# The last unit of an output projection in two parts, and the last tile's normalised rows made later, in a one-core encoder step

## The chip, the cores and the metric

The kernel runs on 1 core of a Trainium2 chip. The metric is the time of one execution on the device, in microseconds (us); the fewer the better. It is written instruction by instruction for each engine (TensorE, called PE in the rows; VectorE, DVE; ScalarE, ACT; GpSimd, POOL; and SyncE, SP, which only issues transfers). Each engine works through its own list in order, and the engines meet only at semaphores.

## The reference, cut to what matters

One step of an encoder layer over 640 tokens (512 of a prompt and 8 x 16 of running streams), 1024 wide. The change touches only what stands between the merged branches and the experts:

```
x = x + merged @ w_out                       # the output projection, 640 x 1024 x 1024
xn = rmsnorm(x, norm2_g)
g_logits = xn @ w_group + b_group            # 4 groups
e_logits = xn @ w_router + b_router          # 16 experts, 4 in a group
g_sel = argmax(g_logits)                     # one group for each token
top_v, top_i = top_k(e_logits of g_sel, 2)   # two experts in it
for e in range(16):                          # experts: w1, w3 (1024 x 512), w2 (512 x 1024)
    h = silu(xn @ w1[e]) * (xn @ w3[e])
    y += combine[:, e] * (h @ w2[e])
y = rmsnorm(x + y, final_norm_g)
```

## The kernel before

The 640 tokens are five tiles of 128 rows, t = 0 to 4. The output projection is cut into ten units of (tile, half of the 1024 columns): units 0 to 4 are the left halves of tiles 0 to 4, units 5 to 9 the right halves. A unit is 24 matmuls into one PSUM bank: for each of eight k, high x high, high x low and low x high parts of a split product. When a unit is done, DVE adds it to the residual x2 (line 1913). After a tile's right half, PE turns that tile (`turn(t)`, line 1706, eight transposes into banks 4 and 5), DVE and ACT copy the two halves of the turned tile into x2T (lines 1930 and 1838), and PE multiplies it with the router's weights (`route(t)`, line 1714, eight products of 20 columns, each recorded as two matmuls). ACT makes the sum of squares of each half (line 1831) and the root (lines 1843 and 1846). DVE makes the inverse root (line 1934) and the normalised rows of the tile (`NORM`, line 1937) in one of two buffers xn2, and SP stores them to a scratch tensor in HBM (line 1623).

Only when the last tile has been routed can DVE choose: from line 1903's `lg` on, a chain of small operations finds the group and the two experts of each token, counts them, and builds the lists of tokens in blocks of 64. PE helps with prefix sums (lines 1742 to 1747) and with products that turn one-hot rows into token numbers (lines 1752 and 1762). POOL then gathers the rows of block 0 from the scratch tensor (line 1659), PE turns them (line 1771), and the loop over blocks begins: up-projection (line 1780, 16 recorded matmuls for each half of k), then the transposes of the hidden rows (1788), then down-projection (1799). The weights of the experts come through three buffers, 6 MB for an expert: w1 and w3 in two halves (`load13`, line 1491, 1 MB for each transfer of a full half of one of the two matrices), and w2 (`load2`, line 1496, 2 MB).

What sets the order around the change is written out by hand: `PE_ORDER` for PE and `DVE_ORDER` for DVE (lines 1553 to 1557), the loop of ACT over tiles (squares, roots, copy; for the last tile the copy comes before the roots), and the code of SP, whose queue is in order: the first expert's `load13` at 699 us, then the five stores of xn2, each waiting for its rows, then a wait for all ten units, then `load2(0, 0)`, the second expert's `load13(1, 1, 0)` and `load13(1, 1, 1)`, and behind a wait for the first gather the rest.

Of the kernel before, what the change touches and what calls it, by code (L numbers as in the profile page):

```python
# [11 lines left out]
ALU = mybir.AluOpType  # L12
AX = mybir.AxisListType

P = 128
D = 1024
KT = D // P
# [1402 lines left out]
def build_rest(nc, A, O, v):  # L1420
# [74 lines left out]
    def load2(eng, e, buf):  # L1495
# [54 lines left out]
    gl_ready, ge_ready, ranks_done, oh_ready = sem("gl_ready"), sem("ge_ready"), sem("ranks_done"), sem("oh_ready")  # L1550
    hot_ready, inv_done, dve4, act4 = sem("hot_ready"), sem("inv_done"), sem("dve4"), sem("act4")
    TURN, ROUTE = "turn", "route"
    PE_ORDER = [0, 1, 2, 3, 4, 5, 6, (TURN, 0), 7, (ROUTE, 0), (TURN, 1), 8, (ROUTE, 1), (TURN, 2), 9,
                (ROUTE, 2), (TURN, 3), (ROUTE, 3), (TURN, 4), (ROUTE, 4)]
    NORM, COPY, SPLIT, GAINED = "norm", "copy", "split", "gained"
    DVE_ORDER = [0, 1, (SPLIT, 0), (SPLIT, 1), 2, (SPLIT, 2), (SPLIT, 3), (GAINED, 0), 3, 4, 5, 6, (COPY, 0), 7, (NORM, 0),
                 (COPY, 1), 8, (NORM, 1), (COPY, 2), (NORM, 2), 9, (COPY, 3), (NORM, 3), (COPY, 4), (NORM, 4)]

    tables, fast_ready, fast_done = sem("tables"), sem("fast_ready"), sem("fast_done")
    gf_in, y_stored = sem("gf_in"), sem("y_stored")  # L1560
# [33 lines left out]

    assert NBUF == 3 and (NE - 1) % NBUF == 0

    if True:
        @block.sync
        def _(sp_):
            def load_x2(t):  # L1600
                sp_.dma_start(x2[:, t, :], xp[:, t, :] if t < NQ else xs).then_inc(x2_in[t], 16)

            sp_.wait_ge(gate_done, ALL_GATES)
            for t in range(2, TT):
                load_x2(t)
            sp_.wait_ge(st_stored, 64)
            sp_.wait_ge(y_zeroed, ZEROED)
            load_x2(0)
            sp_.wait_ge(branch_done, ALL_BRANCHES)
            sp_.dma_start(wo_raw[1][:, :, :], w_out[:, :, OH:]).then_inc(wo_in, 16)  # L1610
            sp_.dma_start(g2[:, :], A["norm2_g"].to_broadcast([P, D])).then_inc(r_in, 16)
            sp_.dma_start(late_k[:, :], A["shape_constants"][:, NK:NK4]).then_inc(r_in, 16)
            sp_.dma_start(wr[:, :, 0:NG], A["w_group"][0].rearrange("(k p) n -> p k n", p=P)).then_inc(r_in, 16)
            sp_.dma_start(wr[:, :, NG:], A["w_router"][0].rearrange("(k p) n -> p k n", p=P)).then_inc(r_in, 16)
            sp_.dma_start(rb[:, 0:NG], A["b_group"].to_broadcast([P, NG])).then_inc(r_in, 16)
            sp_.dma_start(rb[:, NG:], A["b_router"].to_broadcast([P, NE])).then_inc(r_in, 16)
            sp_.wait_ge(merged, KT)
            load_x2(1)
            load13(sp_, 0, 0, 0)
            load13(sp_, 0, 0, 1)  # L1620
            for t in range(TT):
                sp_.wait_ge(xn2_ready, t + 1)
                sp_.dma_start(xn2_d[t * P:(t + 1) * P, :], xn2[t % 2][:, :]).then_inc(xn2_stored[t % 2], 16)
            sp_.wait_ge(mo_done, len(OUT_UNITS))
            load2(sp_, 0, 0)
            load13(sp_, 1, 1, 0)
            load13(sp_, 1, 1, 1)
            sp_.wait_ge(xg_in, 16)
            load2(sp_, 1, 1)
            for half in range(2):  # L1630
                load13(sp_, NBUF - 1, NBUF - 1, half)
            load2(sp_, NBUF - 1, NBUF - 1)
            sp_.wait_ge(xn2_stored[0], 48)
            sp_.wait_ge(xn2_stored[1], 32)
            sp_.wait_ge(tables, 1)

            def refill(e, buf):

                b = sp_.value_load(ovp[0:1, bass.ds(e - (NBUF - 1), 1)], min_val=0, max_val=OVMAX) + (e - (NBUF - 1))
                x = sp_.value_load(turn_of[0:1, bass.ds(e, 1)], min_val=0, max_val=NE - 1)  # L1640
                for half in range(2):
                    sp_.wait_ge(up_done[half], b)
                    load13(sp_, x, buf, half)
                sp_.wait_ge(down_done, b + CREDIT)
                load2(sp_, x, buf)

            with sp_.Fori(0, (NE - 1) // NBUF - 1) as i:
                for buf in range(NBUF):
                    refill(i * 3 + (NBUF + buf), buf)
            refill(NE - 1, 0)  # L1650
            sp_.dma_start(gf[:, :], A["final_norm_g"].rearrange("(o d) -> o d", o=1).to_broadcast([P, D])) \
                .then_inc(gf_in, 16)
# [41 lines left out]
        def _(pe):  # L1694
# [21 lines left out]
                mm.then_inc(rt_done, 1)  # L1716

            for item in PE_ORDER:
                if isinstance(item, tuple):
                    (turn if item[0] == TURN else route)(item[1])  # L1720
                    continue
                u, (t, half) = item, OUT_UNITS[item]
                if t == 0:
                    pe.wait_ge(wo_low, 4 * (half + 1))
                if u >= 4:
                    pe.wait_ge(x2_ready, u - 3)
                elif u >= 2:
                    pe.wait_ge(branch_out, ALL_BRANCHES)
                else:
                    pe.wait_ge(tanh_out, ALL_GATES)  # L1730
                ts = slice(t * P, (t + 1) * P)
                for k in range(KT):
                    if u == 0:
                        pe.wait_ge(ml_ready, k + 1)
                    out = bank[u % 4][:, :]
                    nc.tensor.matmul(out, mh[:, k, ts], wo_hi[half][:, k, :], start=(k == 0), stop=False)
                    nc.tensor.matmul(out, mh[:, k, ts], wo_lo[half][:, k, :], start=False, stop=False)
                    mm = nc.tensor.matmul(out, ml[:, k, ts], wo_hi[half][:, k, :], start=False, stop=(k == KT - 1))
                mm.then_inc(mo_done, 1)

            pe.wait_ge(oh_ready, 1)
            nc.tensor.matmul(bank[7][:, 0:TT * NE], cst[:, K_UPTO:K_UPTO + P], both[:, :, :].rearrange("p e t -> p (e t)"),
# [83 lines left out]
        def _(act):  # L1826
# [25 lines left out]
            for t in range(TT):  # L1852
                squares_of(t, 1)
                if t == TT - 1:
                    copied(t)
                roots(t)
                if t < TT - 1:
                    copied(t)
            act.wait_ge(gl_ready, 1)
            nc.scalar.activation(sm[:, :, 5:10], sm[:, :, 0:5], ACT.Exp).then_inc(ge_ready, 1)  # L1860

# [27 lines left out]
        def _(dve):  # L1889
# [12 lines left out]
            def tt(out, a, b, op):  # L1902
                chain(nc.vector.tensor_tensor(out, a, b, op))

            nc.vector.memset(nblk[:, 0:1], 1.0)
            for item in DVE_ORDER:
                if not isinstance(item, tuple):
                    u, (t, half) = item, OUT_UNITS[item]
                    s = slice(half * 512, (half + 1) * 512)
                    dve.wait_ge(x2_in[t], 16)  # L1910
                    dve.wait_ge(mo_done, u + 1)

                    nc.vector.scalar_tensor_tensor(x2[:, t, s], bank[u % 4][:, :], 0.5, x2[:, t, s],
                                                   ALU.mult, ALU.add).then_inc(x2_ready, 1)
                    continue
                kind, t = item
                if kind == SPLIT:
                    low_of_out(dve, 1, t)
                    continue
                if kind == GAINED:  # L1920
                    dve.wait_ge(r_in, 96)
                    nc.vector.tensor_tensor(wr[:, :, :], wr[:, :, :],
                                            pcol[:, :, R_N2:R_N2 + 1].to_broadcast([P, KT, NG + NE]),
                                            ALU.mult).then_inc(wr_ready, 1)
                    continue
                if kind == COPY:
                    dve.wait_ge(x2t_done, 2 * t + 1)
                    if t >= 1:
                        dve.wait_ge(rt_done, t)
                    nc.vector.tensor_copy(x2T[:, 0:4, :].rearrange("p k q -> p (k q)"), bank[4][:, :]) \  # L1930
                        .then_inc(x2t_dve, 1)
                    continue
                dve.wait_ge(root4, t + 1)
                chain(nc.vector.reciprocal(ss4[:, 2, t:t + 1], ss4[:, 3, t:t + 1]))
                if t >= 2:
                    dve.wait_ge(xn2_stored[t % 2], 16 * (t // 2))
                nc.vector.scalar_tensor_tensor(xn2[t % 2][:, :], x2[:, t, :], ss4[:, 2, t:t + 1], g2[:, :],
                                               ALU.mult, ALU.mult).then_inc(xn2_ready, 1)
            dve.wait_ge(rt_done, TT)
            tt(lg[:, :, :], bank[6][:, 0:TT * 32].rearrange("p (t c) -> p t c", c=32)[:, :, 0:NG + NE],  # L1940
               ss4[:, 2, :].rearrange("p (t o) -> p t o", o=1).to_broadcast([P, TT, NG + NE]), ALU.mult)
# [25 lines left out]
            for i in range(2):  # L1967
# [7 lines left out]
            nc.vector.tensor_tensor_scan(upto[:, :, :].rearrange("p e t -> p (e t)"), keep,  # L1975
                                         both[:, :, :].rearrange("p e t -> p (e t)"), 0.0, ALU.mult, ALU.add) \
                .then_inc(oh_ready, 1)
            tt(gap[:, :, :], top2[:, :, 1:], top1[:, :, 1:], ALU.subtract)
            tt(gap[:, :, :], gap[:, :, :], ghot, ALU.mult)
            nc.vector.tensor_reduce(sm[:, :, 4:5], gap[:, :, :], AX.X, ALU.add)  # L1980
# [200 lines left out]
```

## Time and profile before

| | us |
|---|---|
| median of 3 runs | 1140.92 (1139.84 to 1141.46) |
| the profiled execution, its own time | 1136.79 |
| its span | 1135.0 |
| PE busy | 1058.1 (93%) |
| DVE busy | 513.2 (45%) |
| ACT busy | 274.4 (24%) |
| POOL busy | 454.6 (40%) |

The span is what the profiler covers, from the first to the last instruction; 1.8 us of the execution's time lie around it. Starts of instructions are counted from the start of the span. The busy shares are means over stages with different limits, so what the change can do is read from the stretch between 740 and 800 us, where it acts, and from what follows it.

### The profile page before, as it was taken

To read this page: it belongs to the slowest core of one execution; us is meant where nothing else is said; L and a number is where in the kernel's file an instruction comes from. 1 tells how busy PE (TensorE), PEld (TensorE's weight loads), DVE (VectorE), ACT (ScalarE), POOL (GpSimd) and SP (SyncE) were. 2 spreads that over 40 slices of the span, in tenths; PEclk is the share of its full clock that TensorE was granted. 3 is DMA by queue.
4 is the path that set the end of the run, shared out by engine and by line. 5 is a ranking of instruction groups with operands and counts; after the bars stand their busy time and mean duration, and the time that the engine had idled before them with its cause. 6 is when DMAs were issued, how large, how long until landed. Compare 5 with 4: busy or idle time off the path is not lost. (4 is left out here: it accounts for less than half of the span.)

```text
span 1135.0 us, 19516 instructions
## 1 busy us (share of the span) xinstructions
PE 1058.1 (93%) x6992; PEld 789.3 (70%) x6993; DVE 513.2 (45%) x999; ACT 274.4 (24%) x597; POOL 454.6 (40%) x644
## 2 busy tenths in 40 slices
PE   6999999999999999999999999986999999999960
PEld 5888888888888888999999998873333333333320
DVE  4457686777778786950041234245111111111116
ACT  5215252433424252530021122220000000000002
POOL 5466283728273655867788820001010101010013
PEclk9999999999999999999999999987999999999995
DMA  7364342433424242142236216139994894899967
GB/s 225 101 159 116 82 136 77 120 102 95 122 75 121 75 124 74 56 131 75 75 99 226 81 66 207 74 122 388 398 394 155 297 396 158 299 399 394 399 238 277
DMA packets 187756, 204.47 MB, mean 180 GB/s; under 512 B 11160, under 2 KB 134936, under 8 KB 187688
## 3 DMA queue, kind: packets, MB, share of 16 engines
q1 hardware_dynamic: 172344, 177.31, 46.9%
q10 hardware_dynamic: 11584, 13.37, 3.6%
q0 software_dynamic: 3760, 12.85, 3.1%
q8 instruction: 47, 0.77, 0.3%
q14 instruction: 21, 0.17, 0.0%
HBM read 180.37 MB, written 22.95 MB: 179 GB/s over the span
## 5 line engine op out<-in xcount | busy, mean ns | idle before, releaser
L203 POOL TENSOR_TENSOR wh<-raw,zcol 128x256 fp32r<-128x256 f32 x280 | 191.9, 685 | 219.1 <-DMA raw<-in_w_in 163.5
L206 POOL TENSOR_TENSOR wl<-raw,wh 128x256 fp32r<-128x256 f32 x280 | 222.6, 795 | 22.0
L1780 PE MATMUL bank<-w,g 128*64 128x512 f32 x704 | 160.3, 598 | 4.5 <-DMA w<-in_w 2.6
L646 PE MATMUL bank<-xh,wh 128*128 128x320 f32 x448 | 142.6, 318 | 0.0
L647 PE MATMUL bank<-xl,wh 128*128 128x320 f32 x448 | 138.5, 309 | 0.0
L648 PE MATMUL bank<-xh,wl 128*128 128x320 f32 x448 | 138.5, 309 | 0.0
L1780 PEld LDWEIGHTS bank<-w,g 128*64 128x64 f32 x704 | 48.7, 137 | 96.7 <-issue 92.7
L1681 POOL TENSOR_TENSOR xn<-xn 128x1 f32<-128x1 f32 x27 | 5.2, 193 | 270.3 <-DVE idx L1894 268.0
L646 PE MATMUL bank<-wh,xh 128*128 128x256 f32 x320 | 93.6, 292 | 0.9 <-POOL wl L206 0.9
L646 PEld LDWEIGHTS bank<-xh,wh 128*128 128x128 f32 x448 | 84.1, 188 | 11.6 <-issue 11.5
L647 PE MATMUL bank<-wl,xh 128*128 128x256 f32 x320 | 90.3, 282 | 0.0
L648 PE MATMUL bank<-wh,xl 128*128 128x256 f32 x320 | 90.2, 282 | 0.0
L647 PEld LDWEIGHTS bank<-xl,wh 128*128 128x128 f32 x448 | 84.2, 188 | 0.2 <-issue 0.2
L648 PEld LDWEIGHTS bank<-xh,wl 128*128 128x128 f32 x448 | 84.2, 188 | 0.0
L1799 PE MATMUL bank<-w,xn 128*64 128x512 f32 x352 | 80.4, 598 | 0.6 <-ACT xn L1866 0.6
L2060 DVE COPY xn<-bank 128x256 f32<-128x256 f32 x27 | 11.5, 424 | 153.3 <-PE bank L1788 153.3
L867 PE MATMUL bank<-bh,wh 128*128 128x320 f32 x256 | 79.1, 309 | 0.0
L868 PE MATMUL bank<-bl,wh 128*128 128x320 f32 x256 | 79.0, 309 | 0.0
L869 PE MATMUL bank<-bh,wl 128*128 128x320 f32 x256 | 79.0, 309 | 0.0
L1900 DVE COPY g<-bank 128x512 f32<-128x512 f32 x28 | 19.4, 692 | 107.4 <-PE bank L1771 107.4
L646 PEld LDWEIGHTS bank<-wh,xh 128*128 128x128 f32 x320 | 61.2, 191 | 8.7 <-issue 6.8
L647 PEld LDWEIGHTS bank<-wl,xh 128*128 128x128 f32 x320 | 61.2, 191 | 0.0
(300 smaller groups left out, 1949.8 us busy)
## 6 DMA issues: line engine op xcount, KB each, us to landing
w<-in_w SPq DMA_DIRECT2D x44, 1024.0 KB, 15.2
raw<-in_w_in SPq DMA_DIRECT2D x54, 512.0 KB, 4.2
w<-in_w SPq DMA_DIRECT2D x11, 2048.0 KB, 15.2
late<-in_w SPq DMA_DIRECT2D x10, 1024.0 KB
on<-in_w SPq DMA_DIRECT2D x5, 2048.0 KB, 17.0
kc<-in_cache_k SPq DMA_DIRECT2D x8, 1024.0 KB, 7.0
vc<-in_cache_v SPq DMA_DIRECT2D x8, 1024.0 KB, 6.3
late<-in_w SPq DMA_DIRECT2D x10, 768.0 KB, 13.6
```

Of the source, the lines that this page charges most:

```text
L203: nc.gpsimd.tensor_tensor(wh[:, k, j, :], r[:, k, :], zcol[:, 0:1].rearrange("p (a b) -> p a b", a=1) .to_broadcast([P, KT // PIECES, P]), ...
L206: ins = nc.gpsimd.tensor_tensor(wl[:, k, j, :], r[:, k, :], wh[:, k, j, :].bitcast(F32), ALU.subtract)
L646: nc.tensor.matmul(out, ah, bh, start=(k == 0), stop=False)
L647: nc.tensor.matmul(out, ah, bl, start=False, stop=False)
L648: mm = nc.tensor.matmul(out, al, bh, start=False, stop=(k == len(pairs) - 1))
L867: nc.tensor.matmul(out, wh[:, k, j, :], bh[:, k, c], start=(k == 0), stop=False)
L868: nc.tensor.matmul(out, wh[:, k, j, :], bl[:, k, c], start=False, stop=False)
L869: mm = nc.tensor.matmul(out, wl[:, k, j, :], bh[:, k, c], start=False, stop=(k == KT - 1))
L1780: mm = nc.tensor.matmul(UPB[j * SLOT:(j + 1) * SLOT, :], xe[:, c, half * SLOT:(half + 1) * SLOT], up_rows(buf, k, k + 1)[:, 0, :, j * HF:( ...
L1799: mm = nc.tensor.matmul(DNB[x * SLOT:(x + 1) * SLOT, :], hT[:, c, j * SLOT:(j + 1) * SLOT], w2b[buf][:, k, x * HD:(x + 1) * HD], start=(k ...
L1900: nc.vector.tensor_copy(xe[:, :, :].rearrange("p c q -> p (c q)"), TOKB[:, :]).then_inc(xe_ready, 1)
L2060: nc.vector.tensor_copy(hT[:, :, :].rearrange("p c q -> p (c q)"), HIDB[:, 0:2 * P]).then_inc(ht_ready, 1)
```

## The change

Three things move; no arithmetic changes.

1. Unit 9 (the right half of tile 4) is issued in two parts, k = 0 to 3 and k = 4 to 7, of 12 matmuls each. `route(2)` and `turn(3)` come between the parts.
2. DVE adds unit 9 to x2 after COPY 3 and NORM 3 rather than before them. NORM 4 is split: the inverse root stays ahead of the choice, and the normalised rows are made in the middle of the choice, behind the prefix scan. Their store is issued from ACT's queue, ahead of its Exp, rather than from SP's.
3. `load13(1, 1, 0)`, two transfers of 1 MB, is issued on SP as soon as unit 4 is done, ahead of the stores, rather than after unit 9.

```diff
-    PE_ORDER = [0, 1, 2, 3, 4, 5, 6, (TURN, 0), 7, (ROUTE, 0), (TURN, 1), 8, (ROUTE, 1), (TURN, 2), 9,
-                (ROUTE, 2), (TURN, 3), (ROUTE, 3), (TURN, 4), (ROUTE, 4)]
+    PE_ORDER = [0, 1, 2, 3, 4, 5, 6, (TURN, 0), 7, (ROUTE, 0), (TURN, 1), 8, (ROUTE, 1), (TURN, 2), (PART, 9, 0, 4),
+                (ROUTE, 2), (TURN, 3), (PART, 9, 4, KT), (ROUTE, 3), (TURN, 4), (ROUTE, 4)]
...
-                 (COPY, 1), 8, (NORM, 1), (COPY, 2), (NORM, 2), 9, (COPY, 3), (NORM, 3), (COPY, 4), (NORM, 4)]
+                 (COPY, 1), 8, (NORM, 1), (COPY, 2), (NORM, 2), (COPY, 3), (NORM, 3), 9, (COPY, 4)]
...
+    def store_normed(eng, t):
+        eng.wait_ge(xn2_ready, t + 1)
+        eng.dma_start(xn2_d[t * P:(t + 1) * P, :], xn2[t % 2][:, :]).then_inc(xn2_stored[t % 2], 16)
...
-            for t in range(TT):
-                sp_.wait_ge(xn2_ready, t + 1)
-                sp_.dma_start(xn2_d[t * P:(t + 1) * P, :], xn2[t % 2][:, :]).then_inc(xn2_stored[t % 2], 16)
+            sp_.wait_ge(mo_done, TT)
+            load13(sp_, 1, 1, 0)
+            for t in range(TT - 1):
+                store_normed(sp_, t)
             sp_.wait_ge(mo_done, len(OUT_UNITS))
             load2(sp_, 0, 0)
-            load13(sp_, 1, 1, 0)
             load13(sp_, 1, 1, 1)
...
-                for k in range(KT):
+                for k in range(k0, k1):
...
-                mm.then_inc(mo_done, 1)
+                if k1 == KT:
+                    mm.then_inc(mo_done, 1)
...
+            store_normed(act, TT - 1)
             act.wait_ge(gl_ready, 1)
...
+            inverse_root(TT - 1)
             dve.wait_ge(rt_done, TT)
...
                 .then_inc(oh_ready, 1)
+            normed(TT - 1)
             tt(gap[:, :, :], top2[:, :, 1:], top1[:, :, 1:], ALU.subtract)
```

On PE, from the last three matmuls of unit 9 to the first instruction of the choice, the kernel before has (wo_high and wo_low are the split projection weights, mh and ml the split merged rows; the row with 20 columns is a router, the one from `cst,x` a turn):

```order
L1736 MATMUL bank<-wo_high_62,mh 128x512
L1737 MATMUL bank<-wo_low_60,mh 128x512
L1738 MATMUL bank<-wo_high_62,ml 128x512
L1714 MATMUL bank<-wr,x2T 128x20 [waits x2t_act,x2t_dve,wr_ready]
L1714 MATMUL bank<-wr,x2T 128x20 x7
L1706 MATMUL bank<-cst,x 128x128 [waits x2t_act,x2t_dve,x2_ready]
L1706 MATMUL bank<-cst,x 128x128 x7
L1714 MATMUL bank<-wr,x2T 128x20 [waits x2t_act,x2t_dve,wr_ready]
L1714 MATMUL bank<-wr,x2T 128x20 x7
L1706 MATMUL bank<-cst,x 128x128 [waits x2t_act,x2t_dve,x2_ready]
L1706 MATMUL bank<-cst,x 128x128 x7
L1714 MATMUL bank<-wr,x2T 128x20 [waits x2t_act,x2t_dve,wr_ready]
```

The changed kernel has, from the end of unit 9's second part on:

```order
L1743 MATMUL bank<-wo_high_62,mh 128x512
L1744 MATMUL bank<-wo_low_60,mh 128x512
L1745 MATMUL bank<-wo_high_62,ml 128x512
L1720 MATMUL bank<-wr,x2T 128x20 [waits x2t_act,x2t_dve,wr_ready]
L1720 MATMUL bank<-wr,x2T 128x20 x7
L1712 MATMUL bank<-cst,x 128x128 [waits x2t_act,x2t_dve,x2_ready]
L1712 MATMUL bank<-cst,x 128x128 x7
L1720 MATMUL bank<-wr,x2T 128x20 [waits x2t_act,x2t_dve,wr_ready]
L1720 MATMUL bank<-wr,x2T 128x20 x7
L1750 MATMUL bank<-both,cst 128x80 [waits oh_ready]
```

One router and one turn (of tiles 2 and 3) have left the stretch behind the projection; they stand 12 matmuls earlier.

On DVE the changed kernel has, at the prefix scan in the middle of the choice (`upto`; `place` is the first operation that needs PE's sums):

```order
L1988 TENSOR_TENSOR both<-oh 128x5x16 [waits dve4]
L1991 SCALAR_TENSOR_TENSOR upto<-late_k,both 128x80 [waits oh_ready]
L1921 SCALAR_TENSOR_TENSOR xn_0<-x,ss,g 128x1024 [waits xn2_stored0]
L1912 TENSOR_TENSOR gap<-top 128x20
L1912 TENSOR_TENSOR gap<-gap,hot 128x20 [waits dve4]
L1997 TENSOR_REDUCE sm<-gap 128x5 [waits dve4]
L1998 TENSOR_TENSOR sm<-lg,top 128x5x4
L2003 SCALAR_TENSOR_TENSOR place<-both,bank 128x5 [waits dve4,ranks_done]
```

The row of `xn_0` is new at this place; before, it stood ahead of the choice.

On SP the difference between the two kernels, from the first expert's first weights on, is:

```order
 L1491 DMA w_0<-in_w 128x4x512 x4
-L1623 DMA xn_scratch<-xn_0 128x1024 [waits xn2_ready]
-L1623 DMA xn_scratch<-xn_1 128x1024 [waits xn2_ready]
-L1623 DMA xn_scratch<-xn_0 128x1024 [waits xn2_ready]
-L1623 DMA xn_scratch<-xn_1 128x1024 [waits xn2_ready]
-L1623 DMA xn_scratch<-xn_0 128x1024 [waits xn2_ready]
+L1491 DMA w_1<-in_w 128x4x512 [waits mo_done]
+L1491 DMA w_1<-in_w 128x4x512
+L1601 DMA xn_scratch<-xn_0 128x1024 [waits xn2_ready]
+L1601 DMA xn_scratch<-xn_1 128x1024 [waits xn2_ready]
+L1601 DMA xn_scratch<-xn_0 128x1024 [waits xn2_ready]
+L1601 DMA xn_scratch<-xn_1 128x1024 [waits xn2_ready]
```

Two weight transfers have moved ahead of the stores, and four of the five stores are left.

## Rows read from the trace of the kernel before

**Rows 1.** Windows: stretch, length, busy of each engine, granted PE clock, DMA share, GB/s

```profile
716.00:736.00 20.00, 20.00 (x101) 16.67 (x100) 4.19 (x7) 5.11 (x12) 0.00 (x0) 1.00 0.00 1
761.00:777.00 16.00, 5.97 (x34) 4.15 (x34) 11.68 (x44) 0.23 (x1) 1.22 (x2) 0.50 0.99 354
791.00:1100.00 309.00, 305.02 (x1422) 102.48 (x1422) 50.92 (x133) 26.09 (x53) 31.15 (x54) 1.00 0.87 327
```

**Rows 2.** Waits of PE in the block loop: total, times, longest

```profile
PE bank L1780 <- DMA w<-in_w: 2.6, 1, 2.6
```

**Rows 3.** Timeline of PE, unit 9 to the last router: start, duration, instruction, idle before

```profile
744.05 1.07 PE L1706 MATMUL bank<-cst,x 128*128 128x128 f32 x8
744.88 0.48 PE L1736 MATMUL bank<-wo_high,mh 128*128 128x512 f32 x1
...
750.52 1.86 PE L1714 MATMUL bank<-wr,x2T 128*128 128x20 f32 x16
752.22 1.07 PE L1706 MATMUL bank<-cst,x 128*128 128x128 f32 x8
754.07 2.06 PE L1714 MATMUL bank<-wr,x2T 128*128 128x20 f32 x16 [0.78 <-ACT x2T L1838]
755.97 1.95 PE L1706 MATMUL bank<-cst,x 128*128 128x128 f32 x8
758.69 3.58 PE L1714 MATMUL bank<-wr,x2T 128*128 128x20 f32 x16 [0.78 <-ACT x2T L1838]
```

**Rows 4.** Window of half a microsecond, PE alone: length, PE busy, granted clock, DMA

```profile
755.50:756.00 0.50, 0.50 (x6) 0.73 0.42 172
```

**Rows 5.** Timeline of DVE, from the last unit's addition to the token lists

```profile
750.80 0.69 DVE L1913 SCALAR_TENSOR_TENSOR x<-bank,x 128x512 f32<-128x512 f32 x1 [3.99 <-PE bank L1738]
...
759.29 1.28 DVE L1937 SCALAR_TENSOR_TENSOR xn<-x,ss,g 128x1024 f32<-128x1024 f32 x1
762.31 0.26 DVE L1903 TENSOR_TENSOR lg<-bank,ss 128x100 f32<-128x100 f32 x1 [1.73 <-PE bank L1714]
...
767.16 0.15 DVE L1903 TENSOR_TENSOR gap<-top 128x20 f32<-128x20 f32 x1
...
768.44 0.16 DVE L1986 SCALAR_TENSOR_TENSOR place<-both,bank 128x5 f32<-128x5 f32 x1 [0.62 <-PE bank L1747]
...
778.58 0.36 DVE L2035 TENSOR_TENSOR at_block<-at_block,cst 128x190 f32<-128x190 f32 x1
779.39 0.69 DVE L1900 COPY g<-bank 128x512 f32<-128x512 f32 x1 [0.46 <-PE bank L1771]
...
781.70 0.26 DVE L2050 TENSOR_SCALAR idxt<-bank,cst 128x38 f32<-128x38 f32 x1
```

**Rows 6.** Timeline of PE, from the first gathered rows to block 1

```profile
778.24 1.12 PE L1771 MATMUL bank<-cst,xg 128*128 128x128 f32 x4 [5.82 <-DMA xg<-xn_scratch,idx]
779.28 2.36 PE L1762 MATMUL bank<-at_block,at_place 128*64 128x38 f32 x40
781.44 7.85 PE L1780 MATMUL bank<-w,g 128*64 128x512 f32 x32
789.22 0.66 PE L1771 MATMUL bank<-cst,xg 128*128 128x128 f32 x4
791.78 3.65 PE L1780 MATMUL bank<-w,g 128*64 128x512 f32 x16 [1.90 <-DVE g L2070]
```

**Rows 7.** Timeline of POOL, the first two gathers

```profile
771.67 1.11 POOL L1659 DMA_INDIRECT xg<-xn_scratch,idx  x1 [111.32 <-DVE idx L1996]
...
782.94 0.95 POOL L1675 DMA_INDIRECT xg<-xn_scratch,idx  x1 [10.04 <-DVE idx L1894]
```

**Rows 8.** Timeline of SP's queue, an issue late in the block loop

```profile
1008.05 12.65 SPq L1491 DMA_DIRECT2D w<-in_w  x4
```

**Rows 9.** Time to landing of the last store, issued at 760.6

```profile
xn_scratch<-xn SPq DMA_DIRECT2D x1, 512.0 KB, 3.2
```

**Rows 10.** Time to landing of all 28 gathers of line 1675

```profile
DMA to landing us min/median/max: 3.2/6.1/7.8
```

More of the change, by code:

```diff
@@ L1552, in build_rest @@
     TURN, ROUTE = "turn", "route"
-    PE_ORDER = [0, 1, 2, 3, 4, 5, 6, (TURN, 0), 7, (ROUTE, 0), (TURN, 1), 8, (ROUTE, 1), (TURN, 2), 9,
-                (ROUTE, 2), (TURN, 3), (ROUTE, 3), (TURN, 4), (ROUTE, 4)]
+    PART = "part"
+    PE_ORDER = [0, 1, 2, 3, 4, 5, 6, (TURN, 0), 7, (ROUTE, 0), (TURN, 1), 8, (ROUTE, 1), (TURN, 2), (PART, 9, 0, 4),
+                (ROUTE, 2), (TURN, 3), (PART, 9, 4, KT), (ROUTE, 3), (TURN, 4), (ROUTE, 4)]
     NORM, COPY, SPLIT, GAINED = "norm", "copy", "split", "gained"
     DVE_ORDER = [0, 1, (SPLIT, 0), (SPLIT, 1), 2, (SPLIT, 2), (SPLIT, 3), (GAINED, 0), 3, 4, 5, 6, (COPY, 0), 7, (NORM, 0),
-                 (COPY, 1), 8, (NORM, 1), (COPY, 2), (NORM, 2), 9, (COPY, 3), (NORM, 3), (COPY, 4), (NORM, 4)]
+                 (COPY, 1), 8, (NORM, 1), (COPY, 2), (NORM, 2), (COPY, 3), (NORM, 3), 9, (COPY, 4)]
     tables, fast_ready, fast_done = sem("tables"), sem("fast_ready"), sem("fast_done")
@@ L1718, in _ @@
             for item in PE_ORDER:
-                if isinstance(item, tuple):
+                if isinstance(item, tuple) and item[0] != PART:
                     (turn if item[0] == TURN else route)(item[1])
                     continue
-                u, (t, half) = item, OUT_UNITS[item]
+                u, k0, k1 = item[1:] if isinstance(item, tuple) else (item, 0, KT)
+                t, half = OUT_UNITS[u]
                 if t == 0:
@@ L1903, in tt, with inverse_root, normed @@
                 chain(nc.vector.tensor_tensor(out, a, b, op))
+            def inverse_root(t):
+                dve.wait_ge(root4, t + 1)
+                chain(nc.vector.reciprocal(ss4[:, 2, t:t + 1], ss4[:, 3, t:t + 1]))
+            def normed(t):
+                if t >= 2:
+                    dve.wait_ge(xn2_stored[t % 2], 16 * (t // 2))
+                nc.vector.scalar_tensor_tensor(xn2[t % 2][:, :], x2[:, t, :], ss4[:, 2, t:t + 1], g2[:, :],
+                                               ALU.mult, ALU.mult).then_inc(xn2_ready, 1)
             nc.vector.memset(nblk[:, 0:1], 1.0)
@@ L1932, in _ @@
                     continue
[L1933 to L1938, printed above, removed]
+                inverse_root(t)
+                normed(t)
+            inverse_root(TT - 1)
             dve.wait_ge(rt_done, TT)
```

## The prediction, made before the changed kernel was run

> **What bounds the kernel now.** I read the windows first. In the block loop, from 791 to 1100 us, PE is busy 305 of 309 us at full clock, while the DMA engines are busy 0.87 of it; only one wait of PE for weights, 2.6 us, stands in that stretch [rows 1, 2]. So that loop is PE's, and it ends later or earlier by what its start moves. Ahead of it lies a hole: from 761 to 777 us PE is busy 6 of 16 us at half the clock (1.2 GHz), while DVE is busy 11.7 us with the choice of experts [rows 1]. There the time is set by a chain: last unit of the projection, routers and turns of the last tiles, choice, gather, block 0.
>
> I read that chain from PE's timeline. I call E the moment at which the projection ends, 750.52. Behind it PE still has three routers and two turns in a row: router 2 at E, turn 3 at E+1.70, router 3 at E+3.55, turn 4 at E+5.45, router 4 at E+8.17, and that one lasts 3.58 us [rows 3]. DVE begins the choice (`lg`) at 762.31, E+11.79 [rows 5]. Two idle spells of 0.78 us are waits for ACT's copy of the turned tile. The rest of the delay is clock: it fell from 2.4 to 1.2 GHz at about 755.8, in the window that shows 0.73, that is 5.2 to 5.3 us after the projection's last matmul [rows 4]. Router 2 took 1.86 us before it fell, router 4 took 3.58 after [rows 3].
>
> **Part 1, unit 9 in two.** The same matmuls are issued, so what counts is which waits and half-clock times go. A turn at full clock takes 0.83 us to the next start (744.05 to 744.88), a router 1.70 (750.52 to 752.22), and a turn followed by its own router 1.85, copies included (752.22 to 754.07) [rows 3].
> - Between turn 3 and router 3 there were 1.85 us instead of 0.83. Now the 12 matmuls of the second part, 2.8 us (half of 750.52 less 744.88), stand there and cover the copies: 1.02 us saved. If they did not cover, those 1.02 would stay.
> - Router 3 took 1.90 us to the next start, its end at the lower clock; now 1.70: 0.20 saved.
> - Turn 4 to router 4 took 2.72 us at half clock; now 1.85, since the new E' is followed by only 1.70 us of router before it: 0.87 saved.
> - Router 4 took 3.58 us; at full clock 1.86: 1.72 at most. Turn 4 would start at E'+1.70 and router 4 at E'+3.55, to end at E'+5.4. If the clock again falls 5.25 us behind the last projection matmul, it is slower only at its very end, by 0.15. If it falls before E'+3.55, the 1.72 are lost whole. I take 0.4 as the loss, nearer to the row, because the fall of one execution need not be that of the next.
> - One more change from turns back to projection matmuls: the first after a turn lasts 0.48 rather than 0.39 [rows 3], so 0.09 lost.
>
> Sum: 1.02 + 0.20 + 0.87 + 1.72 - 0.09 = 3.72 saved at most, 3.32 taken, 2.0 at worst. Turn 4 needs unit 9 added to x2: that ended at E+0.97 before [rows 5], against E'+1.70 for the turn, if DVE is free. It is: COPY 3 and NORM 3 (about 2.1 us: a copy of 0.69, a small inverse root and 1.28 [rows 5]) now follow turn 3 by 0.7 us and are over about 1 us before E'. Were they not, turn 4 would wait for them. The inverse root of tile 4 depends on turn 4's copies as before and is due by E'+5.0 at the latest (NORM 4 stood 3.3 us behind turn 4's start, and that at half clock [rows 3, 5]), ahead of `lg`.
>
> A rule of the Trainium skill bears here ("TensorE: Matmul & The Clock Gate", What's actually happening: throttled by default, "activity releases the throttle", an idle array falls back to half). The trace agrees on the two levels, 1.00 and 0.50; but the clock fell with a pause of only 0.78 us behind it, so small matmuls after it did not hold it. Taken as a rule on idleness alone it would leave router 4 at full clock, and the sum would be 3.6 instead of 3.2.
>
> **Part 2, normalised rows behind the scan.** Before, NORM 4 (1.28 us) lay in DVE's wait for router 4 and cost nothing [rows 5]. Now it stands between the scan and `gap`. There the cover is the 0.62 us for which DVE waited for PE's sums before `place` [rows 5]: 1.28 - 0.62 gives +0.65, and everything from `place` to the token lists is that much later against `lg`. Behind it on DVE is queued the whole choice, and PE and POOL wait for it. With nothing hidden it would be 1.28.
>
> The store follows the rows: `lg`+4.85 (767.16 - 762.31) + 1.28 = `lg`+6.1 in place of 760.6. It lands some 3.2 us later [rows 9], at `lg`+9.4. The gather of block 0 was issued at `lg`+9.36 [rows 7] and will be at `lg`+10.0 by the line above. So the store is hidden, by 0.6 us. ACT has nothing else due: its Exp waits for DVE, and the result is used only after block 0's lists.
>
> **Part 3, weights of expert 1.** The 2 MB go to a stretch in which the DMA engines moved nothing (716 to 736: 1 GB/s) [rows 1]; cost nil, and they are landed before the first store at 736. SP's remaining 4 MB start at E' instead of behind the last store, issued at 760.6 [rows 9], and at 354 GB/s [rows 1] need 11.8 us, until about 765. Then the engines stand idle until the first gather lands, which SP waits for. So the gather of block 0 finds them free: 3.2 us, the shortest of all gathers, instead of 6.5 (778.24 - 771.67) [rows 7, 10]. Block 0's rows are there at `lg`+13.2, long before the first token list. PE then turns them early, and the first half of the 40 products (line 1762) runs behind the first list. Before, turn and products (1.04 + 2.16 us) all stood behind the gather's landing [rows 6]. Now only the second half, 1.1 us, stands behind the last `at_block`.
>
> What I can keep of this is bounded by the second gather. Let H be the end of the lists (778.94 before, that is 778.58 + 0.36). Before, up-projection began at H+2.50 and ended at H+10.28, just when the second gather landed; now it would begin at H+1.15 and end near H+8.9, but the second gather is issued only after DVE's copy and six small operations. That chain ran from 779.39 and loses its 0.45 us start delay and about 0.1 of wait at 781.70 [rows 5], so the gather lands at H+9.7 instead of H+10.3. Gain 0.53, not 1.35. The start of the up-projection ran at half clock; a later rise can cost up to the 0.8 us of margin and then a little more, which I count in the range only.
>
> The store now leaves from ACT rather than SP. By the Trainium skill ("DMA: Bandwidth & Descriptors", Issuing engines are not separate DMA queues) that buys no bandwidth, as all run on the same 16 engines. The trace agrees as far as it goes: the last store, with SP's weights right behind it, landed in 3.2 us [rows 9]. By the page ACT's store is delayed by weights still moving, which is the third rival below.
>
> **The sum.** 3.32 - 0.65 + 0.53 = 3.2 us earlier at block 1 (791.78 before). From there PE carries it to the end. The one weight wait goes with it too: SP's issue at 1008.05 begins after a pause of SP [rows 8], so the loads before that wait are themselves timed by PE. Against the profiled execution: 1136.8 - 3.2 = 1133.6. That execution lies 4.1 us below the median of the runs shown, so against the median: 1140.9 - 3.2 = 1137.7.
>
> **Rivals.**
> - *Router 4 at half clock.* The clock falls before E'+3.55. For it: the low activity begins at E', and the level already fell during such work. Against it: 5.25 us in the trace. Gain 3.72 - 1.72 - 0.65 + 0.53 = 1.9, time 1139.0; with turn 4 slow too (0.87) gain 1.0, time 1139.9.
> - *Given back in the loop.* If the weights near the end came at a time of their own, the 2.6 us wait would grow by 3.2 and the end would not move: 1140.9. For it: the DMA engines are 0.87 busy. Against it: SP's pause before 1008 [rows 8].
> - *Store and first gather late.* The one that ends on the other side. The store is now issued while expert 1's weights may still be moving, and the gather behind it. If both took as long as the slowest gather, 7.8 us, the rows would be there at `lg`+6.1+7.8+7.8 = `lg`+21.7 instead of `lg`+15.9 (778.24 - 762.31). Turn and products follow with 3.2 us, and the second gather behind them; block 1 would be 2.5 us later than before: 1143.4. It decides from 13.1 us for the two together; I expect 6.4, since the weights should be done by 765 and the store is issued at about 764.8.
> - *The split does not do what it says*, because turn 4 waits for DVE: part of 3.3 goes, at most 1 us, inside the range.
>
> **How the numbers follow.** Forecast mechanism 0.66, gain 2.3 to 4.1 (worst, 0.8 less by the margins above; best, full clock and an earlier rise): 1136.8 to 1138.6. Half clock 0.20, given back 0.09, late store 0.05. The range leaves out the last two and half of the tail of the second, and adds what three runs scatter (about 0.8): 1136.2 to 1139.7. A difference of 0.2%, 2.3 us, is about what a measurement of this kernel tells from no change. The forecast's gain is above it but for some 3 in 100; half clock falls under it nearly always, and so does given back: faster 0.64, same 0.31, slower 0.05.
>
> **What would show it.** In the profile after: no idle before router 3; router 4 of about 1.9 to 2.3 us; `lg` near 758.9; `place` waiting for nothing; the first gather landing in about 3.3 us and DMA idle ahead of it; block 1 near 788.6; the end near 1131.8. I am wrong if router 4 takes 3.6 us, if the wait for the second gather in front of block 1 grows above 1 us, or if the loop from block 1 to the end is longer than before.

## The result, and the profile after

Over 11 runs of each on the same chips the changed kernel takes 1135.17 us (1131.56 to 1137.91) and the kernel before 1137.92 (1135.87 to 1141.46). The ratio is 0.9975, its 95% interval 0.9963 to 0.9987, that is 1.5 to 4.2 us saved. Timed again later in another set, against 35 runs of the kernel before, it gave 0.9982 (0.9964 to 1.0000). So the change is a small gain, near the edge of what this measurement can tell. The 1140.92 us that stood ahead of the prediction were the median of three runs, and lay 3.0 above the median of eleven.

The profiled execution of the changed kernel has a span of 1134.8 us and a time of 1136.58, nearly those of before (1135.0 and 1136.79). Where it won and where it lost is read in two stretches. First PE behind the projection (start, duration, instruction, idle before); these rows answer [rows 3] and [rows 6]:

```profile
743.19 0.48 PE L1743 MATMUL bank<-wo_high,mh 128*128 128x512 f32 x1
...
746.05 1.85 PE L1720 MATMUL bank<-wr,x2T 128*128 128x20 f32 x16
747.75 1.07 PE L1712 MATMUL bank<-cst,x 128*128 128x128 f32 x8
748.58 0.48 PE L1743 MATMUL bank<-wo_high,mh 128*128 128x512 f32 x1
...
751.45 1.86 PE L1720 MATMUL bank<-wr,x2T 128*128 128x20 f32 x16
753.15 1.07 PE L1712 MATMUL bank<-cst,x 128*128 128x128 f32 x8
755.00 2.94 PE L1720 MATMUL bank<-wr,x2T 128*128 128x20 f32 x16 [0.78 <-ACT x2T L1846]
...
771.71 1.11 PE L1779 MATMUL bank<-cst,xg 128*128 128x128 f32 x4 [2.82 <-DMA xg<-xn_scratch,idx]
774.40 2.36 PE L1770 MATMUL bank<-at_block,at_place 128*64 128x38 f32 x40 [1.58 <-DVE at_block L2052]
776.55 8.57 PE L1788 MATMUL bank<-w,g 128*64 128x512 f32 x32
785.34 0.66 PE L1779 MATMUL bank<-cst,xg 128*128 128x128 f32 x4 [0.22 <-DMA xg<-xn_scratch,idx]
787.93 3.65 PE L1788 MATMUL bank<-w,g 128*64 128x512 f32 x16 [1.94 <-DVE g L2087]
```

Router 3 follows the second part at once, with no wait; router 4 starts 3.55 us behind the projection's end E' (751.45) and takes 2.94 us. From unit 9's first matmul to block 1's first up-projection matmul it is 44.74 us (787.93 - 743.19), against 46.90 before (791.78 - 744.88): 2.16 saved. I call this the stretch. (Unit 9 itself began 1.7 us earlier; that came from ahead of the change.)

DVE in the same execution, to compare with [rows 5]: the choice (from `lg` on) starts at 758.05, the last tile's rows stand behind the scan, and `place` no longer waits for PE.

```profile
758.05 0.26 DVE L1912 TENSOR_TENSOR lg<-bank,ss 128x100 f32<-128x100 f32 x1 [2.48 <-PE bank L1720]
...
762.89 1.26 DVE L1921 SCALAR_TENSOR_TENSOR xn<-x,ss,g 128x1024 f32<-128x1024 f32 x1
764.07 0.17 DVE L1912 TENSOR_TENSOR gap<-top 128x20 f32<-128x20 f32 x1
...
764.91 0.16 DVE L2003 SCALAR_TENSOR_TENSOR place<-both,bank 128x5 f32<-128x5 f32 x1 [0.16 <-DVE sm L1998]
...
775.04 0.36 DVE L2052 TENSOR_TENSOR at_block<-at_block,cst 128x190 f32<-128x190 f32 x1
```

The windows, as in [rows 1]: the moved 2 MB fill part of the stretch that was empty, and between SP's weights and the first gather the DMA engines are nearly idle (share 0.29 from 764 to 772).

```profile
716.00:736.00 20.00, 20.00 (x105) 16.85 (x104) 4.72 (x7) 5.76 (x14) 0.00 (x0) 1.00 0.32 112
751.00:764.00 13.00, 7.49 (x49) 7.07 (x47) 6.98 (x21) 1.80 (x5) 0.00 (x0) 0.68 0.97 359
764.00:772.00 8.00, 3.66 (x25) 1.97 (x26) 6.11 (x23) 1.51 (x2) 1.22 (x2) 0.50 0.29 105
```

From block 1 to the end it took 346.87 us against 343.22, that is 3.65 longer, and this is why the two profiled executions look alike. The place is the wait for the last expert's weights. After:

```profile
1077.33 3.65 PE L1788 MATMUL bank<-w,g 128*64 128x512 f32 x16 [0.23 <-DMA w<-in_w]
...
1084.18 6.63 PE L1788 MATMUL bank<-w,g 128*64 128x512 f32 x16 [2.83 <-DMA w<-in_w]
```

Before:

```profile
1087.65 3.65 PE L1780 MATMUL bank<-w,g 128*64 128x512 f32 x16 [2.57 <-DMA w<-in_w]
```

The waits grew by 0.49 us (0.23 + 2.83 against 2.57). Behind the wait the 16 matmuls took 6.63 us instead of 3.65: the clock had fallen to its lower level during the wait, as the granted clock (third value from the end) of two windows shows. That is 2.98 us.

```profile
1082.00:1084.00 2.00, 0.00 (x0) 0.00 (x0) 0.00 (x0) 0.00 (x0) 0.00 (x0) 0.85 1.05 413
1084.00:1086.00 2.00, 1.82 (x6) 0.59 (x8) 0.00 (x0) 0.00 (x0) 0.00 (x0) 0.50 1.03 418
```

The experiments tell whether this belongs to the change.

### The profile page after: what moved, and what is told of

It is laid out like the page before. It is cut to its first block and busy times, and to the rows that moved or that the text cites. A ratio compares the mean times of both kernels' runs of the same rounds, so it can differ in the third digit from the quotient of the medians.

```text
span 1134.8 us, 19516 instructions
## 1 busy us (share of the span) xinstructions
PE 1058.4 (93%) x6992; PEld 787.1 (69%) x6993; DVE 512.1 (45%) x999; ACT 274.4 (24%) x597; POOL 454.8 (40%) x644
## 5 line engine op out<-in xcount | busy, mean ns | idle before, releaser
L1788 PE MATMUL bank<-w,g 128*64 128x512 f32 x704 | 164.0, 609 | 5.0 <-DMA w<-in_w 3.1
```

Source lines behind the costliest of these rows:

```text
L1788: mm = nc.tensor.matmul(UPB[j * SLOT:(j + 1) * SLOT, :], xe[:, c, half * SLOT:(half + 1) * SLOT], up_rows(buf, k, k + 1)[:, 0, :, j * HF:( ...
```

## The experiments

Every kernel was also profiled, so the stretch can be read apart from the rest. H is the end of the token lists, E' (or E) the end of the projection.

**Part 1 alone.** PE's order and the place of unit 9 on DVE as in the changed kernel; the rest as before.

```diff
-                 (COPY, 1), 8, (NORM, 1), (COPY, 2), (NORM, 2), (COPY, 3), (NORM, 3), 9, (COPY, 4)]
+                 (COPY, 1), 8, (NORM, 1), (COPY, 2), (NORM, 2), (COPY, 3), (NORM, 3), 9, (COPY, 4), (NORM, 4)]
...
-            sp_.wait_ge(mo_done, TT)
-            load13(sp_, 1, 1, 0)
-            for t in range(TT - 1):
+            for t in range(TT):
                 store_normed(sp_, t)
             sp_.wait_ge(mo_done, len(OUT_UNITS))
             load2(sp_, 0, 0)
+            load13(sp_, 1, 1, 0)
             load13(sp_, 1, 1, 1)
...
-            store_normed(act, TT - 1)
...
-            inverse_root(TT - 1)
             dve.wait_ge(rt_done, TT)
...
-            normed(TT - 1)
```

> Part 1 alone: unit 9 in two parts, but the last tile's rows made ahead of the choice and stored from SP, and expert 1's weights at their old place. I measure the stretch from unit 9's first matmul to block 1's first up-projection matmul: 46.9 us in the kernel before, 44.7 in the changed one. My theory: the split gives the whole saving, the other two parts take 0.7 us on DVE and give about 0.4 back at the first gather. So here the choice (from lg to the end of the token lists) is 16.6 us again, not 17.35, the first gather takes 6 to 7 us because 6 MB of weights start behind the store, and the stretch is 44.3 us if router 4 takes 2.9 us (43.3 with router 4 at 1.9, 45.0 at 3.6). Rival: the early store-free SP queue is needed for the gain; then the first gather holds back block 0 and the stretch is above 45.5. Time against the kernel before: -2.6 us (ratio 0.9977).

Measured: ratio 0.9976 (0.9960 to 0.9992), stretch 44.53 us (743.26 to 787.79) with router 4 at 3.04.

```profile
743.26 0.48 PE L1742 MATMUL bank<-wo_high,mh 128*128 128x512 f32 x1
...
755.08 3.04 PE L1719 MATMUL bank<-wr,x2T 128*128 128x20 f32 x16 [0.78 <-ACT x2T L1845]
...
773.79 1.12 PE L1778 MATMUL bank<-cst,xg 128*128 128x128 f32 x4 [5.52 <-DMA xg<-xn_scratch,idx]
...
776.99 8.33 PE L1787 MATMUL bank<-w,g 128*64 128x512 f32 x32
...
787.79 3.65 PE L1787 MATMUL bank<-w,g 128*64 128x512 f32 x16 [1.88 <-DVE g L2083]
```

The choice took 16.63 us, and the first gather 6.28 (767.51 to 773.79, as [rows 7] and [rows 6] had 6.57). The split alone gives what the whole change gives; the other two parts together are worth nothing measurable.

**Part 2 alone.** PE's order and the place of unit 9 on DVE as before, weights as before, the rows behind the scan and stored from ACT.

```diff
-                (ROUTE, 2), (TURN, 3), (PART, 9, 4, KT), (ROUTE, 3), (TURN, 4), (ROUTE, 4)]
+                (ROUTE, 2), (TURN, 3), (ROUTE, 3), (TURN, 4), (ROUTE, 4)]
...
-                 (COPY, 1), 8, (NORM, 1), (COPY, 2), (NORM, 2), (COPY, 3), (NORM, 3), 9, (COPY, 4)]
+                 (COPY, 1), 8, (NORM, 1), (COPY, 2), (NORM, 2), 9, (COPY, 3), (NORM, 3), (COPY, 4)]
...
-            sp_.wait_ge(mo_done, TT)
-            load13(sp_, 1, 1, 0)
             for t in range(TT - 1):
...
             load2(sp_, 0, 0)
+            load13(sp_, 1, 1, 0)
```

> Part 2 alone: unit 9 whole as before, weights of expert 1 behind unit 9 as before, only the last tile's rows made behind the scan and stored from ACT. My theory: DVE's choice takes 17.35 us instead of 16.6, but SP no longer waits for the last rows, so its 6 MB start some 10 us earlier, are done before the first gather, and that gather takes about 3.4 us instead of 6.5. Net: the stretch from unit 9's first matmul to block 1 is 47.3 us against 46.9 before, that is the time +0.4 us, no measurable change. Rival: the rows behind the scan cost their whole 1.28 us and the freed queue gives nothing; then the stretch is 48.2.

Measured: ratio 1.0009 (0.9994 to 1.0024), stretch 48.81 us, 1.91 more than the 46.90 before. Of this, 0.77 is clock ahead of the choice (`lg` at 18.20 behind unit 9's first matmul, against 17.43), 0.74 is the longer choice (17.37 against 16.63), and 0.78 is the length of block 0's up-projection (8.63 us against 7.85), which goes by the clock too: in the second trace of the kernel before it is 8.90. Against these, the up-projection began 0.44 us sooner behind H (H+2.06 against H+2.50). Without the two clock terms the stretch is 47.3 us, as expected, but not quite by the way expected: the gather did land in 3.5 us, yet it was issued at `lg`+12.7, against `lg`+10.1 in the changed kernel. The next run shows the same thing in the changed kernel's order.

**Part 3 undone.** The changed kernel with expert 1's first weights at their old place.

```diff
-            sp_.wait_ge(mo_done, TT)
-            load13(sp_, 1, 1, 0)
             for t in range(TT - 1):
                 store_normed(sp_, t)
             sp_.wait_ge(mo_done, len(OUT_UNITS))
             load2(sp_, 0, 0)
+            load13(sp_, 1, 1, 0)
             load13(sp_, 1, 1, 1)
```

> The changed kernel with part 3 undone: expert 1's first 2 MB are loaded behind unit 9 again, so 6 MB start there in place of 4. My theory: 6 MB at 385 GB/s need 16.3 us from 0.2 us behind the end of the projection, and the first gather is issued 16.7 us behind it, so it is still free or nearly so (3.5 to 4.5 us) and the stretch stays at 44.7 us, same time as the changed kernel. Rival: the early load is what frees the DMA engines; then the first gather takes 6 to 7 us, turn and 40 products stand behind it, and the stretch is 46.0 us.

Measured: ratio 0.9988 (0.9971 to 1.0004), stretch 46.50 us, 1.76 over the changed kernel's. Of this, 0.59 is router 4 at half clock nearly throughout (3.54 us), and 1.17 is behind `lg`. The up-projection of block 0 began at H+1.99 rather than H+1.15; it also took 9.22 us against 8.57, which is clock, so of the 1.17 some 0.5 us is the late start and the rest clock. My theory was wrong here, and the rival only half right. The first gather itself was quick, 3.5 us, but POOL could not issue it. POOL's timeline in this kernel, where the wait ends on the store of the rows, not on DVE's index:

```profile
775.34 1.11 POOL L1664 DMA_INDIRECT xg<-xn_scratch,idx  x1 [112.64 <-DMA xn_scratch<-xn]
```

and in the changed kernel:

```profile
768.14 1.11 POOL L1665 DMA_INDIRECT xg<-xn_scratch,idx  x1 [109.47 <-DVE idx L2013]
```

The time to landing of ACT's store is 6.2 us with part 3 undone, and 2.6 in the changed kernel (kernel with part 3 undone first):

```profile
xn_scratch<-xn ACTq DMA_DIRECT2D x1, 512.0 KB, 6.2
```

```profile
xn_scratch<-xn ACTq DMA_DIRECT2D x1, 512.0 KB, 2.6
```

With 6 MB behind unit 9 the weights were still moving when the store was issued (768.83; from 766 to 770 the DMA engines moved 385 GB/s); with 4 MB they were done, or nearly (store issued at 764.18; 225 GB/s from 764 to 766). So part 3 has a use: it pays for what part 2 would otherwise cost. That is the mechanism of the late-store rival of the prediction, kept off by the early load; store and gather together took 9.7 us here, still under the 13.1 from which that rival would have decided. It also is the rule quoted there from the Trainium skill ("DMA: Bandwidth & Descriptors", Issuing engines are not separate DMA queues): transfers issued by different engines run on the same 16 DMA engines and interleave. The trace agrees, with ACT's store at 6.2 us beside SP's weights and 2.6 us behind them.

**The rows ahead of the choice again.** The changed kernel, with NORM 4 back in DVE's wait for router 4, still stored from ACT.

```diff
             inverse_root(TT - 1)
+            normed(TT - 1)
             dve.wait_ge(rt_done, TT)
...
-            normed(TT - 1)
             tt(gap[:, :, :], top2[:, :, 1:], top1[:, :, 1:], ALU.subtract)
```

> The changed kernel with one thing undone: the last tile's rows are made ahead of the choice again, in DVE's wait for router 4, but are still stored from ACT. My theory: the rows cost nothing there, lg starts as in the changed kernel (8.0 us after the last part... that is about 6.6 us behind the projection's end at router 4 = 2.9 us), the choice takes 16.6 us instead of 17.35, the first gather still takes about 3.5 us, and the stretch is 44.0 us against 44.7: 0.7 us faster than the changed kernel. Rival: the rows hold up lg or their store, now among 4 MB of weights, lands so late that the first gather waits; then the stretch is 44.7 or more.

Measured: ratio 0.9973 (0.9957 to 0.9989), stretch 44.14 us though router 4 ran at half clock throughout (3.57). From `lg` to block 1 it was 28.71 us against 29.88 in the changed kernel: 0.74 on the choice (H at `lg`+16.61 rather than `lg`+17.35), the rest from the second gather and the up-projection. DVE shows the rows made and DVE idle again before `lg`:

```profile
757.74 1.29 DVE L1921 SCALAR_TENSOR_TENSOR xn<-x,ss,g 128x1024 f32<-128x1024 f32 x1
760.75 0.26 DVE L1912 TENSOR_TENSOR lg<-bank,ss 128x100 f32<-128x100 f32 x1 [1.73 <-PE bank L1720]
```

The store, now issued at 759.05 among SP's 4 MB, took 8.1 us, as the rival feared:

```profile
xn_scratch<-xn ACTq DMA_DIRECT2D x1, 512.0 KB, 8.1
```

But it was issued 11 us ahead of the gather (770.10), so it was hidden. How early the store is issued matters here, not only what it meets. So making the rows behind the scan costs 0.7 us and has no return of its own. In the runs' times this is inside the scatter; in the trace it is plain. Against the split alone, the same stretch from `lg` is 0.92 us shorter (28.71 against 29.63): with the last store off SP's queue and the early load, the first gather lands in 3.6 us rather than 6.3. So these two, which were not tried apart, give something once the rows stand ahead of the choice; in the runs' times that too is inside the scatter (0.9973 against 0.9976).

**Block 1's row numbers first.** The kernel above, with `idxt` and `indices(1)` moved right behind `tokens_out(0)`.

```diff
             tokens_out(0)
+            dve.wait_ge(inv_done, 1)
+            chain(nc.vector.tensor_scalar(idxt[:, :], bank[4][:, 0:NROWS], cst[:, K_PIECE:K_PIECE + 1], None, ALU.add))
+            indices(1)
             tt(larger[:, :, :], at_turn[:, :, :],
...
-            dve.wait_ge(inv_done, 1)
-            chain(nc.vector.tensor_scalar(idxt[:, :], bank[4][:, 0:NROWS], cst[:, K_PIECE:K_PIECE + 1], None, ALU.add))
-            indices(1)
             dve.wait_ge(ge_ready, 1)
```

> A version meant to beat both: the last tile's rows ahead of the choice (as in the run before), and the row numbers of block 1 made right behind the copy of block 0's turned rows, ahead of six small table operations of DVE. The second gather is then issued about 0.5 us earlier against the end H of the token lists (H+2.75 in place of H+3.24), and lands at about H+9.1 in place of H+9.56. My theory: from lg to block 1 it takes 28.3 us, against 28.7 without this and 29.9 in the changed kernel. Rival: the up-projection of block 0 is what block 1 waits for (it ends at H+8.9 to H+9.7, by the clock), and then nothing is gained: 28.7.

> The same kernel without the filler, traced again beside it. By either theory 5.5 to 7.2 us from the projection's end to lg, depending on where the clock falls; its choice from lg to H 16.6 us and the second gather issued at H+2.65. If the six small table operations moved behind it cost nothing, block 1 starts at lg+28.2 to 28.7.

> As the run before, a third trace without the filler: 5.5 to 7.2 us from the projection's end to lg. Three traces with and three without then stand side by side.

Measured: ratio 0.9970 (0.9952 to 0.9988). The second gather was issued at H+2.65 as expected, but from `lg` to block 1 the three traces give 28.50, 29.14 and 29.18 us, where 28.3 was expected and the rival had 28.7. Block 0's up-projection is what ends last there, and its length goes by the clock (8.26, 8.89 and 8.93 us). At the same length (8.27 us in the trace ahead of this edit, 28.71) the edit gained 0.2 us. So the rival holds in the main.

**A filler between turn 4 and router 4.** The kernel above with one product that nothing reads, in PE's 0.78 us wait; it adds work and changes no result.

```diff
                     (turn if item[0] == TURN else route)(item[1])
+                    if item == (TURN, TT - 1):
+                        nc.tensor.matmul(bank[3][:, :], ident, cst[:, 0:512], start=True, stop=True)
                     continue
```

> The kernel of the run above with one product of 512 columns that nothing reads (written to a bank that is free), put between turn 4 and router 4, where PE waits 0.78 us for ACT's copy. It tells whether router 4 is slow because the work behind the projection is too light to hold the clock. Theory: with the filler the clock stays at 2.4 GHz through router 4 more often; router 4 takes 1.9 us and starts 0.1 to 0.3 us later, and from the projection's end to lg it takes 5.6 us instead of 6.6 (clock falling at the end) or 7.2 (half throughout). Rival: the filler does not hold the clock; where the clock has fallen it takes 2 us itself in a gap of 0.8, and router 4 starts 1.3 us later.

> The kernel with the filler product between turn 4 and router 4, traced again, since one trace of it shows one place of the clock's fall only. Theory that the filler holds the clock: from the projection's end to lg it takes 5.5 to 5.7 us again (router 4 at full clock). Rival, that the first trace was chance: 5.5 to 8.5 us, wider than the 5.6 to 7.2 of the kernels without filler, since a filler at half clock takes 2 us in a gap of 0.8.

> As the run before, a third trace of the same kernel: 5.5 to 5.7 us from the projection's end to lg if the filler holds the clock, up to 8.5 us if it does not.

Measured: ratio 0.9963 (0.9947 to 0.9978), median 1133.8 us. Three traces of three have the filler and router 4 at full clock, 5.52 us from E' to `lg`. The rows of the first:

```profile
752.99 1.02 PE L1728 MATMUL bank<-cst 128*128 128x512 f32 x2
753.93 1.93 PE L1720 MATMUL bank<-wr,x2T 128*128 128x20 f32 x16
```

Without it three of eight traces had that (below), two of them among the three of the very kernel that differs by the filler alone, so three of three is a hint and no proof. The mean granted clock of the 12 timed executions points the same way: 0.974 or more in all 12 with the filler, in 7 of 12 without it. The four executions traced later do not: 1139.46 and 1134.77 us with the filler, 1131.95 and 1134.97 without. By its median this is the fastest kernel of the study, but its interval overlaps with those of the other kernels that have the split.

**Both kernels once more.**

> The changed kernel unchanged, on the chip of the runs above, timed and traced once more. By every theory of the stretch its fixed parts repeat within 0.1 us: projection end 8.26 us behind unit 9's first matmul, router 4 starting 3.54 us behind that, token lists over at lg+17.35, up-projection at H+1.15. What may differ is where the clock falls: router 4 between 1.86 and 3.58 us, and the up-projection matmuls behind the wait for the last expert's weights between 3.65 and 6.6 us. Ratio to the kernel before 0.9975, within the scatter.

> The kernel before, unchanged, traced once more and timed against itself. Theory: the wait for the last expert's weights is about 2.6 us again, and whether the clock falls behind it (up to 3.0 us lost) changes from execution to execution, as does the length of routers 3 and 4; so the stretch is 46.9 us plus or minus about 1.5, and the rest from block 1 to the end between 343.2 and 347 us. Rival: the fall behind the last wait belongs to the changed kernel alone; then the rest is 343.2 us again. Ratio 1.000 within its interval.

Measured: changed kernel 0.9982, as told above; kernel before against itself 1.0000 (0.9984 to 1.0017). The fixed parts repeated: E' at 8.26 us behind unit 9's first matmul, router 4 at E'+3.55, H at `lg`+17.36, up-projection at H+1.15. What moved is the clock. In the changed kernel's second trace router 4 took 1.93 us and the stretch was 43.47 (before: 46.84 in its second trace), but then block 1's first 16 matmuls took 5.35. The kernel before, in its second trace, had the fall behind the last wait too:

```profile
1088.58 5.35 PE L1780 MATMUL bank<-w,g 128*64 128x512 f32 x16 [2.57 <-DMA w<-in_w]
```

So that fall does not belong to the change. The first trace of the kernel before, with 3.65 us there, is the only one of fourteen without it; ten lost 1.4 to 1.7 us and three 2.9 to 3.0. Those three all have the split, but only three traces have the old order, so whether the larger loss goes with the change is open.

## Why the prediction was wrong, and what of it was right

**The time.** The measured 1135.17 us lies 1.0 below the range. The step that failed is the baseline, the term 1140.9 of the sum: the prediction subtracted 3.2 from the median of three runs and allowed 0.8 for their scatter. Over 11 runs the kernel before takes 1137.92 us, 3.0 less; over 35 in each of two later sets 1138.57 and 1138.01; single runs reach from 1134.25 to 1145.18. From 1137.92 the same 3.2 give 1134.7. The profiled execution's own time, 4.1 below the three, was the sign, and it was noted and not used.

**The difference.** Forecast 3.2 us, measured 2.75 (1.5 to 4.2), on the right side, with about the size. That it came so near is in part luck: the steps below add up to less, and the interval is wide. By steps, in the two profiled executions:

| step | forecast | measured |
|---|---|---|
| saved up to `lg` | 3.32 (2.0 to 3.72) | 2.57 |
| rows behind the scan | -0.65 | -0.72 |
| H to block 1 | +0.53 | +0.31 |
| stretch | 3.20 | 2.16 |
| block 1 to the end | 0 | -3.65 |

- *The split.* The waits and their sizes were right: router 3 without idle, router 4 at E'+3.55. The mis-sized term is router 4's clock. I took 0.4 us of loss from one trace's interval of 5.25 us. From E' to `lg` eight traces with the split and no filler give 5.52 to 7.19 us, mean 6.43; three with the old order give 10.82, 11.79 and 12.56, mean 11.72. Less the 2.62 us by which E' comes later, the split saves 2.67 in the mean, not 3.32. With the two later steps (-0.72, +0.31) that makes 2.3 us at block 1. The half-clock rival, given a chance of 0.20, came in three of eight traces (router 4 at 3.54 to 3.57 us); in two the clock fell during router 4 (2.94 and 3.04), in three it stayed (1.93, the full-clock length behind a wait, where the prediction had 1.86). The granted clock, averaged over each kernel's timed executions, moved with the split too: 0.9711 and 0.9715 in the two sets of 35 of the kernel before and 0.9714 with part 2 alone, against 0.9739 with the split alone, 0.9743 and 0.9736 in the changed kernel, and 0.9722 with part 3 undone.
- *The rows.* Right to 0.1 us. DVE's idle 0.62 us was used up, and the last small operation's own delay came on top.
- *The gather.* It landed in 3.6 us (forecast 3.2 to 3.3) and the products ran as said (up-projection at H+1.15). The gain in the end was 0.3 rather than 0.5, since the second gather took 6.7 us, and block 0's up-projection 8.57, the clock rising later than before.
- *The early load.* "Cost nil" was right, its worth was not seen: I put it down to the first gather alone and had the store hidden by 0.6 us. That holds only with the early load; without it the store takes 6.2 us and block 0's up-projection begins 0.84 us later behind H. Even with it the margin is thin: in the second trace of the changed kernel the store took 3.4 us, and the profile puts POOL's wait down to it, though the gather came no later (`lg`+10.09 in both traces).
- *The loop carries the shift.* Right: SP's issue behind its late pause is at 216.5 us behind block 1 (1004.42 - 787.93), before 216.3 (1008.05 - 791.78), and the waits for weights grew by 0.49 us, not by 3.2, which rules the given-back rival out. But a longer loop was one of the prediction's signs of being wrong, and it came: 3.65 us, of which 2.98 is the clock behind the last wait and 0.49 the waits. No row of the first trace showed that clock, since there it did not fall. Less such losses to the clock, the two traces of the kernel before give 343.2 and 343.5 us from block 1 to the end, those of the changed kernel 343.9 and 343.7; the other ten lie between 343.2 and 344.4, so no more than some tenths of a microsecond can come back there.

## What to carry to other kernels

Put the last heavy work behind the small steps that can be had before it, rather than ahead of them; here this alone gave the gain. If a store moves to another engine's queue, look for what its transfers meet: it is the same DMA engines, and a load moved away can be what pays for it. Compare small changes stretch by stretch over several traces, and take the baseline from more than three runs.

## What the runs showed of the hardware

The same program lost a different amount to TensorE's clock from execution to execution. After the wait of 2.6 to 2.8 us near the end, the next 16 matmuls took 3.65 us once, 5.06 to 5.35 in ten traces and 6.57 to 6.63 in three. Router 4, 16 short matmuls, took between 1.93 and 3.58.

The time of the kernel before scatters over some 11 us in 35 runs, and it goes with the mean granted clock of the execution: at 0.974 (five runs) it is 1134.3 to 1136.4 us, at 0.972 (eleven) 1135.5 to 1137.7, at 0.971 (thirteen) 1138.0 to 1141.5, and at 0.967 (one) 1145.2. Part of this arises ahead of the change: unit 9 began between 741.8 and 747.2 us in the fourteen traces, and in the six where it began latest, and only there, the granted clock of a window ahead of it (0 to 75 or 375 to 450 us) was 0.98 rather than 1.00. So the 1.7 us by which unit 9 began earlier in the changed kernel's first trace is within this scatter.

A 512 KB store took 2.6 to 3.4 us where the weights of the other queue had landed or nearly, 6.2 to 6.3 where it was issued near the end of 6 MB of them, and 7.6 to 8.1 where it was issued among 4 MB of them (seven traces). The first gather, half that size, took 3.5 to 3.6 us on free engines and 6.3 to 6.6 with weights moving.

Open: whether the filler holds the clock (three traces are few), and whether the lower clock behind the last wait can be kept away; that was not tried.
